# A decoder block with product-key experts in fp32: token halves interleaved by feature group, other first banks, another split of the low parts

### What does this kernel compute?

```python
def _peer(h, w_query, sub_keys, expert_u, expert_v):
    B, S, D = h.shape
    q = (h @ w_query).reshape(B, S, PEER_HEADS, 2, PEER_KEY_DIM)
    sc = jnp.einsum('bshpk,hpnk->bshpn', q, sub_keys).astype(jnp.float32)
    v1, i1 = lax.top_k(sc[..., 0, :], PEER_TOPK)
    v2, i2 = lax.top_k(sc[..., 1, :], PEER_TOPK)
    n_cand = PEER_TOPK * PEER_TOPK
    cand = (v1[..., :, None] + v2[..., None, :]).reshape(B, S, PEER_HEADS, n_cand)
    cand_idx = (i1[..., :, None] * N_KEYS + i2[..., None, :]).reshape(B, S, PEER_HEADS, n_cand)
    top_s, pos = lax.top_k(cand, PEER_TOPK)
    idx = jnp.take_along_axis(cand_idx, pos, axis=-1)
    g = jax.nn.softmax(top_s, axis=-1).astype(h.dtype)
    n_sel = PEER_HEADS * PEER_TOPK
    nb = (B * S) // PEER_BLOCK
    hb = h.reshape(nb, PEER_BLOCK, D)
    ib = idx.reshape(nb, PEER_BLOCK, n_sel)
    gb = g.reshape(nb, PEER_BLOCK, n_sel)

    def block(args):
        xt, it, gt = args
        u = expert_u[it]
        act = jax.nn.gelu(jnp.einsum('td,tkd->tk', xt, u))
        return jnp.einsum('tk,tkd->td', gt * act, expert_v[it])

    out = lax.map(block, (hb, ib, gb))
    return out.reshape(B, S, D)
```

### Which lines change?

The high and low halves keep their buffer but are stored anew: for every feature chunk, 256 high columns and then 256 low columns, so that the 512 columns of the wide matmul are adjacent, where before they were two runs of 256 with 2048 columns between their starts. Two sub-tiles `HTX` name the halves in this order, for the writers and the 256-column matmuls of this layer.

Tiles 0 and 1 go to banks 0, 1 and 2, 3 (before: 4, 5 and 6, 7), and the first four tiles wait for the copy of their own two banks alone (`sc` at 2, 4, 6, 8). EVEN becomes 512, and it holds for tiles 0 to 46 (before 1152 for tiles 0 to 44, and 1536 for all others): GpSimd makes 1536 of 2048 low columns there. ScalarE keeps its lead of two tiles to tile 47, and the five tile places serve up to tile 46. `low_part` names the place of `LP`.

```diff
--- before.py
+++ after.py
@@ -27,8 +27,8 @@
 MAPS = 3
 LAST_MAPS = MAPS_AT + DENSE // 4 // MAPS
 WIDE = 47
-ROOMY = 45
-EVEN = 1152
+ROOMY = 47
+EVEN = 512
 MOE_PLACES = (0, 1, 2, 3, 4, 5, 6, 9, 10, 11, 12, 13, 14, 15)
 ONCE = (16, 17, 18)
 HALF_Y, RESIDUAL, MEM_HI = 19, 20, 7
@@ -225,7 +225,8 @@
     halves = twin("halves", [P, 2, 8, 256])
     m.HH, m.HL = halves[:, 0], halves[:, 1]
     m.HT = (fr(m.HH[:, :, :]), fr(m.HL[:, :, :]))
-    m.HX = fr(halves[:, :, :, :]).rearrange("p x k t -> p k x t")
+    m.HX = fr(halves[:, :, :, :].rearrange("p x k t -> p (x k t)")).rearrange("p (k x t) -> p k x t", k=8, x=2)
+    m.HTX = (m.HX[:, :, 0], m.HX[:, :, 1])
     m.Y = twin("y", [P, 2, D])
     ii = sb("ii", [P, 2, P])
     m.ii, m.ident, m.iota = ii, ii[:, 0, :], ii[:, 1, :]
@@ -335,7 +336,7 @@
 
     m.QP = DS[:, 0:4096].rearrange("p (j t) -> p j t", j=16)
     m.SC = DS[:, 4096:8192].rearrange("p (b j n) -> p b j n", b=2, j=16)
-    m.LP = [BIG[:, 19456 + 512 * i:19968 + 512 * i].rearrange("p (n t) -> p n t", n=2) for i in range(2)]
+    m.LP = [x.rearrange("p (n t) -> p n t", n=2) for x in (BIG[:, 19456:19968], BIG[:, 19968:20480], DS[:, 0:512], DS[:, 512:1024])]
     m.W = BIG[:, 0:128 * DENSE].rearrange("p (n t) -> p n t", n=128)
     m.keys = tuple(m.tig[:, DENSE * i:DENSE * i + DENSE] for i in range(3))
     lists = m.tig[:, 3 * DENSE:768]
@@ -446,7 +447,7 @@
     add("expert_v", [x for i in range(32) for x in whole(a["expert_v_2"][i])])
     high_in = {x: [split[n] for n in range(n_first, late) if of_high(n) == x] for x in four}
     last_in = lambda x: max([k for k in range(len(slot)) if slot[k] == x] + high_in.get(x, []))
-    order = sorted((0, 1, 2, 5, 6), key=last_in)
+    order = sorted(range(3), key=last_in) + [5, 6]
     slot += [order[i % 5] for i in range(ROOMY)]
     order = sorted(range(3), key=last_in)
     slot += [order[i % 3] for i in range(64 - ROOMY)]
@@ -1265,8 +1266,8 @@
         tile = f["expert_u"] + i
         hi, lo = pe_halves(pe, m, s, t, tile)
         bank = act_bank(i)
-        if i < 2:
-            pe.wait_ge(s.sc, 6 + 2 * i)
+        if i < 4:
+            pe.wait_ge(s.sc, 2 + 2 * i)
         else:
             pe.wait_ge(s.act, i - 1)
         for j in range(2 if i < WIDE else 0):
@@ -1275,14 +1276,14 @@
                 at = 1024 * j + 128 * k
                 if k < 7:
                     pe.matmul(o, hi[:, at:at + P], m.HX[:, k], start=(k == 0), stop=False, skip_group_check=True)
-                ins = pe.matmul(o[:, 0], lo[:, at:at + P], m.HT[0][:, k, :], start=False, stop=False, skip_group_check=True)
+                ins = pe.matmul(o[:, 0], lo[:, at:at + P], m.HTX[0][:, k, :], start=False, stop=False, skip_group_check=True)
                 if k == 7:
                     ins = pe.matmul(o, hi[:, at:at + P], m.HX[:, k], start=False, stop=True, skip_group_check=True)
         for j in range(2 if i >= WIDE else 0):
             for k in range(8):
                 at = 1024 * j + 128 * k
                 ins = pe_pass3(pe, m.PS[:, bank, 256 * j:256 * j + 256], [x[:, at:at + P] for x in (hi, lo)],
-                               [x[:, k, :] for x in m.HT], k == 0, k == 7)
+                               [x[:, k, :] for x in m.HTX], k == 0, k == 7)
         ins.then_inc(s.used, 2)
         for what, b, _ in ROUTING.get(i, ()):
             if what == "share":
@@ -1345,13 +1346,18 @@
 
 def act_bank(i):
 
-    return 4 + 2 * (i % 2) if i < WIDE else 6 + i % 2
+    return 2 * i if i < 2 else 4 + 2 * (i % 2) if i < WIDE else 6 + i % 2
 
 
 def act_columns(m, i):
 
     x, bank = m.PS, act_bank(i)
     return x[:, bank:bank + 2, 0:256] if i < WIDE else x[:, bank, :].rearrange("p (n t) -> p n t", n=2)
+
+
+def low_part(m, i):
+
+    return m.LP[i % 2 + (2 if i >= MAPS_AT else 0)]
 
 
 def share_of(t, n):
@@ -1959,7 +1965,7 @@
                 ve.wait_ge(s.row_mm, u + 1)
                 ve.tensor_copy((m.ROW, m.ROW2)[u], m.PS[:, 0, 0:256]).then_inc(s.row, 1)
             elif what == "peerturn":
-                dve_turn(nc, m, s, "peer", m.g_ffn2, m.HT[1], m.HT[0])
+                dve_turn(nc, m, s, "peer", m.g_ffn2, m.HTX[1], m.HTX[0])
             elif what == "outaturn":
                 dve_group(nc, m, s, "outa", m.oss8b, m.ossb, 1)
                 dve_turn(nc, m, s, "outa", m.gkp[:, 8:16], m.HT[1], m.HT[0])
@@ -2138,7 +2144,7 @@
     def add_halves(i):
         bank = act_bank(i)
         ve.wait_ge(s.part, 1 + i + 1)
-        ve.tensor_tensor(m.PS[:, bank:bank + 2, 0:256], m.PS[:, bank:bank + 2, 0:256], m.LP[i % 2], ALU.add).then_inc(s.added, 1)
+        ve.tensor_tensor(m.PS[:, bank:bank + 2, 0:256], m.PS[:, bank:bank + 2, 0:256], low_part(m, i), ALU.add).then_inc(s.added, 1)
 
     dve_low(nc, m, s, t, first)
     for i in range(64):
@@ -2691,7 +2697,7 @@
                     ins = ac.activation(m.Y[:, b, :], m.X[:, b, :], ACT.Copy, scale=rs[:, b:b + 1])
                 ins.then_inc(s.peer_n, 1)
             elif what == "peerturn":
-                act_turn(nc, m, s, "peer", m.g_ffn2, m.HT[0])
+                act_turn(nc, m, s, "peer", m.g_ffn2, m.HTX[0])
 
     def product(tile, at=None, beats=BEATS2):
         for h in range(2):
@@ -2773,9 +2779,9 @@
 
     act_high(nc, m, s, t, first + 1)
     for i in range(64):
-        if i < ROOMY:
+        if i < MAPS_AT - 1:
             act_high(nc, m, s, t, first + i + 2)
-        elif i > ROOMY:
+        elif i >= MAPS_AT:
             act_high(nc, m, s, t, first + i + 1)
         if i == 63:
             w_high(0)
@@ -2794,7 +2800,7 @@
                     ac.dma_start(m.lists[64 * x:64 * x + 64], m.L3[0:64, :, 64 * x:64 * x + 64]).then_inc(s.moved, 16)
         ac.wait_ge(s.used, t.used[f["expert_u"] + i])
         if i < WIDE:
-            ac.activation(m.LP[i % 2], m.PS[:, act_bank(i):act_bank(i) + 2, 256:512], ACT.Copy).then_inc(s.part, 1)
+            ac.activation(low_part(m, i), m.PS[:, act_bank(i):act_bank(i) + 2, 256:512], ACT.Copy).then_inc(s.part, 1)
             ac.wait_ge(s.added, i + 1)
         if i >= 2:
             ac.wait_ge(s.acts_kept[i % 2], 16 * (i // 2))
```

### What does the profiler show before the change?

The page is one execution under the profiler, slowest core; times in us unless marked ns, Lnnn a source line. Parts: engine busy times, 40 slices in busy tenths (PEclk is TensorE's granted clock), DMA queues, the critical chain, the costliest instruction groups (busy, mean ns, idle before and its releaser), DMA issues.

```text
span 1589.1 us, 22128 instructions
## 1 busy us (share of the span) xinstructions
PE 1528.3 (96%) x8741; PEld 1170.4 (74%) x8741; DVE 957.0 (60%) x1658; ACT 715.4 (45%) x1091; POOL 536.6 (34%) x322
## 2 busy tenths in 40 slices
PE   8999999999889888999999999999999999999998
PEld 6789754445344333888989888888899988888886
DVE  5876522111111111767553699899777869999896
ACT  6666411101001100656452656556588855555544
POOL 4212000000000000413121434434487866888880
PEclk9999999999999999999999999999999999999999
DMA  8457999999999999744443666666443479999994
GB/s 314 145 185 266 399 374 420 421 422 421 422 421 421 421 421 415 255 144 165 141 158 118 237 197 197 200 198 197 144 141 120 163 285 327 359 363 361 359 377 154
DMA packets 100749, 446.85 MB, mean 281 GB/s; under 512 B 11536, under 2 KB 20240, under 8 KB 59040
## 3 DMA queue, kind: packets, MB, share of 16 engines
q1 hardware_dynamic: 86976, 405.96, 68.0%
q0 software_dynamic: 11264, 33.60, 5.7%
q10 hardware_dynamic: 2400, 5.81, 0.9%
HBM read 436.31 MB, written 8.91 MB: 280 GB/s over the span
## 4 chain that ended last, share of the span: by engine, by line
PE 76%; DMA 16%; DVE 4%; ACT 2%; issue 1%; SPq 0%; ACTq 0%; DVEq 0%
PE ps L785 12%; PE ps L1324 10%; PE ps L1277 10%; DMA fix<-in_w_up 7%; PE ps L1316 7%; PE ps L546 7%; PE ps L548 6%; PE ps L547 6%; PE ps L1278 6%; DMA big<-in_w_up 5%; PE ps L1260 3%; DMA halves<-in_w_up 2%; PE ps L1280 1%; PE ps L807 1%; PE ps L852 1%
## 5 line engine op out<-in xcount | busy, mean ns | idle before, releaser
L2853 POOL TENSOR_TENSOR big_parts<-big,fix_parts 128x896 fp32r<-128x896 f32 (+1 forms) x23 | 47.3, 2056 | 551.7 <-ACT fix_parts L2327 551.7
L785 PE MATMUL ps<-big 128*64 128x512 f32 x792 | 212.7, 594 | 19.2 <-DMA big<-in_w_up 8.4
L2327 ACT ACTIVATE fix_parts<-fix 128x2048 fp32r<-128x2048 f32 x71 | 136.0, 1919 | 75.9 <-PE ps L1324 46.2
L785 PEld LDWEIGHTS ps<-big 128*64 128x64 f32 x792 | 71.0, 137 | 131.9 <-issue 130.3
L1277 PE MATMUL ps<-halves_parts,fix_parts 128*128 128x512 f32 x434 | 155.8, 398 | 0.0
L1378 DVE TENSOR_TENSOR fix_parts<-fix,fix_parts 128x1536 fp32r<-128x1536 f32 (+2 forms) x72 | 140.0, 1946 | 23.1 <-ACT fix_parts L2327 19.8
L785 PE MATMUL ps<-fix,big 128*64 128x512 f32 x488 | 133.4, 594 | 9.4 <-DMA fix<-in_w_up 6.6
L2853 POOL TENSOR_TENSOR fix_parts<-fix,fix_parts 128x512 fp32r<-128x512 f32 (+1 forms) x47 | 89.0, 1895 | 155.7 <-ACT fix_parts L2327 145.3
L1856 DVE TENSOR_TENSOR big<-big,ps 128x512 f32<-128x512 f32 x16 | 11.0, 688 | 215.3 <-PE ps L785 215.3
L1278 PE MATMUL ps<-halves_parts,fix_parts 128*128 128x256 f32 x464 | 120.7, 281 | 0.0
L548 PE MATMUL ps<-halves_parts,fix_parts 128*128 128x256 f32 x416 | 117.6, 283 | 0.0
(11 more groups left out here) (450 smaller groups left out, 4205.5 us busy)
## 6 DMA issues: line engine op xcount, KB each, us to landing
fix<-in_expert_u SPq DMA_DIRECT2D x46, 1024.0 KB
fix<-in_expert_v SPq DMA_DIRECT2D x38, 1024.0 KB
big<-in_w_down SPq DMA_DIRECT2D x36, 1024.0 KB, 26.0
big<-in_w_up SPq DMA_DIRECT2D x32, 1024.0 KB, 26.4
big<-in_w_gate SPq DMA_DIRECT2D x31, 1024.0 KB, 23.3
big<-in_expert_v SPq DMA_DIRECT2D x26, 1024.0 KB
fix<-in_w_up SPq DMA_DIRECT2D x23, 1024.0 KB, 26.4
fix<-in_w_gate SPq DMA_DIRECT2D x21, 1024.0 KB, 26.6
```

Of the source, the lines that this page charges most:

```text
L785: ins = pe.matmul(m.PS[64 * i:64 * i + 64, bank, :], lhs(h * k_of // 2 + k, i), view(t.place[t.slot[x]])[:, k, c0:c0 + 512], start=(h + k ...
L2327: nc.scalar.activation(m.fr(t.high[n]), t.place[slot], ACT.Copy).then_inc(s.hi, 1)
L2853: nc.gpsimd.tensor_tensor(m.fr(x[:, at:2048]), x[:, at:2048], m.fr(hi[:, at:2048]).bitcast(F32), ALU.subtract).then_inc(s.lo_g, 1)
```

### How long did it take before?

| | before |
|---|---|
| time, median of 3 runs | 1590.06 us (1589.67 to 1591.22) |
| the profiled execution's own time | 1590.42 us |
| its span in the trace | 1589.1 us |
| PE busy | 1528.3 us (96%) |
| DVE / ACT / POOL busy | 957.0 / 715.4 / 536.6 us |

### Faster or slower?

Run time went up by 0.72%.

The changed kernel takes 1601.65 us (median of 4 runs, 1599.35 to 1603.21) against 1590.36 us before (4 runs): the ratio is 1.0072, with a 95% interval of 1.006 to 1.0084. It is slower by 11.3 us. The profiled execution's span is 1601.9 us.

What follows compares the result with a forecast made beforehand. TensorE was taken to bound the stage, the wide tiles and the narrow ones behind them. From 1590.1 us, 5 for adjacent columns and 1 at tile 47 came off, 1.5 at tile 0 was added: 1585.6 us, between 1582.6 and 1590.9.

Steps and rivals of the forecast that it cites:

- Work moved from VectorE to GpSimd inside the stage: In the wide and narrow tiles: buys nothing by itself, costs only where a low part comes later than TensorE wants it.
- bound by TensorE: In the wide and narrow tiles, TensorE's only idle times: 1.09 us ahead of tile 0, 0.98 us ahead of tile 47.
- The wide matmul (512 columns, 398 ns): In the wide tiles, adjacent columns save at most 9 ns on each of 752 matmuls, at most 6.8 us; 5 us counted.
- Tile 47's low part: Ahead of tile 47: high part comes a tile earlier, so GpSimd's 2.84 us are done in time; 1.0 us gained.
- Tile 0: At the first wide tile: GpSimd's 1536 columns take 3.9 to 5.6 us, start 0.7 to 2.3 us later; 1.5 us lost.
- The freer banks: Ahead of tile 0: bank copies no longer hold TensorE, but GpSimd's 896 columns end 0.1 us before it starts.
- The way named to the other side: No gain from adjacent columns, first low part 2.3 us late, VectorE's routing slowed, holding the stage some 3 us: 1594.5 us.
- the chance given to a slower kernel: For the whole kernel: slower 0.08, against faster 0.58 and within 0.2% 0.34.

### Why was the prediction wrong?

It was forecast that the kernel would get faster by some 4 us, to 1585.6 us, between 1582.6 and 1590.9. It took 1601.65 us, slower by 11.3 us than the 1590.36 us before.

The main cause is the larger share of GpSimd. While a GpSimd instruction that makes a low part runs, a VectorE instruction with both operands in SBUF that starts behind it waits for its end: in the changed kernel 33 low parts of VectorE started so, took 0.92 to 3.41 us instead of 0.68, and all ended 0.55 to 0.56 us after GpSimd's instruction. That instruction grew from 896 columns (2.12 us where undisturbed) to 1536 (3.5 us). VectorE's routing consists in good part of such instructions, TensorE needs the routing's result after tiles 22 and 45, where it transposes it, and the additions of the halves in every tile, and VectorE was so late that TensorE stood: 3.4 us at the first transposes alone. In all, ten of the 94 groups of 16 matmuls in the wide tiles took longer than before, by 12.4 us together. With the share alone changed in the kernel before, the ratio was 1.0071 (1.0054 to 1.0088), as with the whole change (1.0072); with the share alone put back in the changed kernel it was 0.9999 (0.999 to 1.0009).

That the waiting is for a whole instruction, and not a lower rate while both run, is shown by these ends and by cutting GpSimd's 1536 columns into three instructions: the routing's last step of 128 columns fell from 2.95 us to 0.84 (0.29 before the change), and the kernel from 1.0072 to 1.0044 of the time before. VectorE's additions with one operand in PSUM did not wait: they took 693 ns on average, as before (692). The Trainium skill, page "SBUF — State Buffer", section "SBUF: two separate sides", says of the port pair that the two engines share that, of a VectorE instruction with two inputs in SBUF and a GpSimd instruction that reads SBUF, the one that starts first holds the pair for the whole instruction and the other is blocked. The traces agree, by the numbers above.

The steps of the prediction, one by one:

- Work moved from VectorE to GpSimd inside the stage was said to buy nothing and to cost only where a tile's low part comes later than TensorE wants it. This is the step that failed. It looked at the low part's arrival and at TensorE's idle time, and left out the second cost: VectorE is no free neighbour of GpSimd. The move took 640 columns a tile off VectorE (in tiles 0 to 44; 1.35 us a low part to 0.68 us, both undisturbed), and yet VectorE's busy time in the wide tiles rose from 232.5 to 246.6 us, since the waiting counts as busy. The profile of before showed the effect already: the low part of 1152 columns took 1.35 us when GpSimd was idle, and 1.55 to 1.93 us, 1.80 on average, in the 11 tiles in which GpSimd's instruction had started first.
- The stage was said to be bound by TensorE, whose only waits were 1.09 us ahead of tile 0 and 0.98 us ahead of tile 47. That was so, but with little room behind it. VectorE was busy for 87% of the wide tiles (232.5 of 266.0 us), and for 84% of the part in which the routing's long steps lie (27.8 of the 33 us from 980 to 1013 us). With the change it was busy for 42.1 of 43.0 us there (980 to 1023 us). TensorE had no waits before because the routing came to the transposes some 2 us early: its last step ended at 1008.1 us, and the transposes started at 1010.18.
- The wide matmul (512 columns, 398 ns) was to gain up to 9 ns from adjacent columns. This term was sized at 5 us and is nothing, a second error beside the step that failed. The mean stayed at 398 ns with the new layout and the old share; the 389 ns of the other 512-column matmul come from elsewhere, and the runs don't say from where. Even with the rest of the forecast right, the kernel would have come to about 1590 us.
- Tile 47's low part was to come in time, for 1.0 us gained. Right in the trace: the 0.98 us of waiting are gone. With the share put back, the stretch from tile 47 to the end took 441.6 us (441.8 before), so nothing of it was lost again there; but a gain of 1.0 us is below what the times can show (0.999 to 1.0009 of the time before). The 2.84 us that were read as the time of GpSimd's 512 columns were for the most part waiting: VectorE's low part of this tile had started 0.05 us earlier and took 1.76 us, and 512 columns undisturbed took GpSimd 1.29 us.
- Tile 0 was to start 0.7 to 2.3 us later. Right, at the low end: GpSimd's 1536 columns took 3.94 us (estimated 3.9 to 5.6), and TensorE waited 1.79 us instead of 1.09. But the estimate was right by luck: it took the step from 2.84 us at 512 columns to 3.25 us at 896 for the price of columns, and both rows hold a wait for VectorE. Undisturbed, 512, 896 and 1536 columns took 1.29, 2.12 and 3.5 us. So the rows on which the prediction was built already showed the blocking that it left out. The freer banks gave nothing, since GpSimd's part ends later than the bank copies; with the share alone changed and the old banks, TensorE waited 1.8 us as well. Both before and after, TensorE starts 0.1 us behind GpSimd.
- The way named to the other side had VectorE's routing slowed by GpSimd's use of memory, for some 3 us, and came to 1594.5 us (its terms add up to 1594.4). That was the right path, though without the waiting for a whole instruction; the size was a quarter of the 12.4 us that the wide tiles lost, and the chance given to a slower kernel, 0.08, was far too small.

A part of the 12.4 us is the clock: after 3.4 us of idling at the first transposes TensorE ran at a granted 0.50 (1.2 GHz) from about 1018 to 1021 us. The group of matmuls that holds both is longer by 5.2 us, of which 3.4 are the wait; so the clock accounts for the rest, at most 1.8 us.

### What carries over to other kernels?

Before a share of elementwise work moves from VectorE to GpSimd, look in the trace at VectorE instructions with two SBUF operands that overlap a GpSimd instruction: if they take longer there than elsewhere (1.80 us on average against 1.35 us here), the moved work can come back as waiting, and each wait lasts as long as the rest of the running GpSimd instruction, whatever the size of VectorE's own. Shorter GpSimd instructions brought back only about half of the loss here. An engine that isn't on the critical path can still have little room (VectorE was busy for 87% of the wide tiles): follow what TensorE needs from it at fixed points (here two transposes, 2 us early) before adding a delay. A difference of a few ns in the mean duration of two matmuls with other neighbours isn't a gain in hand: here the 9 ns had nothing to do with the adjacent columns.

### What did the runs show of the hardware that was not expected?

- The waiting goes both ways. Where a VectorE instruction of this kind was running, GpSimd's instruction took longer instead: cut into three pieces and beside a routing instruction of 2048 columns, the 1536 columns took 6.27 us, where a single instruction takes 3.5 us undisturbed.
- Two operands in SBUF are not the only case. With GpSimd's columns in three instructions, a cast of 64 x 128 that ran beside them took 0.92 us, where it took 0.21 us in the changed kernel with GpSimd idle, and an operation with a scalar of the same size 1.21 us, where it took 0.22.
- Two runs of 256 columns that start 2048 columns apart cost TensorE nothing in the wide matmul against 512 adjacent ones: 398 ns in both.
